# The v products' stage in pairs: two expert tiles in one VectorE or ScalarE operation

**Profile.** One profiled execution on the slowest core, in us unless ns is written; L12 is line 12 of the kernel. 1 busy time (PEld: TensorE's weight loads), 2 busy tenths in 40 slices (PEclk: granted clock), 3 DMA queues, 4 the chain that ended last, 5 costly groups with the idle time before them and its releaser, 6 DMA issues.

```text
span 2011.3 us, 27895 instructions
## 1 busy us (share of the span) xinstructions
PE 1937.0 (96%) x10341; PEld 1714.5 (85%) x10341; DVE 1489.4 (74%) x2727; ACT 719.0 (36%) x1324; POOL 481.5 (24%) x240
## 2 busy tenths in 40 slices
PE   5999998999999989999999999999999999999998
PEld 3889776889877888899999999999988888888886
DVE  5677445364475545787889999997689889899895
ACT  4110234010252243344443444444444444444443
POOL 0443202343213113100111521111222323332221
PEclk9999999999999999999999999999999999999999
DMA  6335511354212422257767688888999999999993
GB/s 253 105 106 182 172 54 48 106 191 147 63 43 73 158 80 88 72 173 255 234 225 241 231 318 297 299 296 300 412 395 401 401 400 398 400 398 401 400 375 115
DMA packets 212642, 467.99 MB, mean 233 GB/s; under 512 B 13576, under 2 KB 157120, under 8 KB 193344
## 3 DMA queue, kind: packets, MB, share of 16 engines
q1 hardware_dynamic: 194112, 332.54, 47.6%
q0 software_dynamic: 18432, 134.23, 16.9%
HBM read 412.19 MB, written 54.53 MB: 232 GB/s over the span
## 4 chain that ended last, share of the span: by engine, by line
PE 52%; DVE 2%; DMA 2%; ACT 1%; issue 0%; POOLq 0%; POOL 0%; SPq 0%; ACTq 0%; DVEq 0%
PE xin_out L2038 26%; PE xin_ps_u L1994 22%; PE xin_out L2016 4%; DMA con_raw<-in_expert_u 2%; DVE in_ulo L2156 1%; ACT in_uhi L2067 0%; DVE experts_rows L1787 0%; DVE experts_acc L1806 0%; DVE over_s_stage L2170 0%; ACT L2109 0%; ACT over_v_vhi L2074 0%; DVE over_v_vlo L2305 0%; POOLq L95 0%; POOL xin_x L2147 0%; DVE over_s_stage L2253 0%
## 5 line engine op out<-in xcount | busy, mean ns | idle before, releaser
L1780 POOL DMA_INDIRECT experts_rows<-in_expert_rows,experts_idx x128 | 247.3, 1932 | 873.2 <-DVE experts_acc L1806 738.4
L1994 PE MATMUL xin_ps_u<-con_h_hi,in_uhi 128*128 128x384 f32 x1024 | 349.0, 341 | 9.4 <-DVE in_ulo L2156 7.2
L1994 PE MATMUL xin_ps_u<-con_h_hi,in_ulo 128*128 128x384 f32 x1024 | 343.3, 335 | 0.0
L1994 PE MATMUL xin_ps_u<-con_h_lo,in_uhi 128*128 128x384 f32 x1024 | 343.3, 335 | 0.0
L2038 PE MATMUL xin_out<-over_v_vhi,xin_whi 128*128 128x512 f32 x768 | 239.1, 390 | 2.1 <-DVE xin_wlo L2307 2.0
L2038 PE MATMUL xin_out<-over_v_vhi,xin_wlo 128*128 128x512 f32 x768 | 238.8, 390 | 0.0
L2038 PE MATMUL xin_out<-over_v_vlo,xin_whi 128*128 128x512 f32 x768 | 238.5, 390 | 0.0
L2156 DVE TENSOR_TENSOR in_ulo<-con_raw,in_uhi 128x1024 fp32r<-128x1024 f32 x127 | 155.5, 1224 | 78.3 <-ACT in_uhi L2067 75.9
L488 POOL TENSOR_TENSOR weights_wlo<-con_raw,weights_whi 128x2048 fp32r<-128x2048 f32 x32 | 147.5, 4609 | 251.9 <-DVE weights_whi L561 251.9
L1994 PEld LDWEIGHTS xin_ps_u<-con_h_hi,in_uhi 128*128 128x128 f32 x1024 | 193.1, 189 | 13.7 <-DVE in_ulo L2156 11.1
L1994 PEld LDWEIGHTS xin_ps_u<-con_h_lo,in_uhi 128*128 128x128 f32 x1024 | 193.2, 189 | 0.0
(11 more groups left out here) (344 smaller groups left out, 3742.4 us busy)
## 6 DMA issues: line engine op xcount, KB each, us to landing
con_raw<-in_expert_u SPq DMA_DIRECT2D x128, 512.0 KB, 4.7
con_raw<-in_expert_v SPq DMA_DIRECT2D x128, 512.0 KB, 12.0
con_raw<-in_w_in SPq DMA_DIRECT2D x38, 1024.0 KB, 6.0
act_scratch<-in_act SPq DMA_DIRECT2D x128, 192.0 KB, 2.4
experts_hot<-act_scratch SPq DMA_DIRECT2D x128, 192.0 KB, 11.8
gate_scratch<-in_stage SPq DMA_DIRECT2D x12, 1024.0 KB, 7.1
gate_scratch<-over_s_stage SPq DMA_DIRECT2D x12, 1024.0 KB, 7.7
experts_hot<-gate_scratch SPq DMA_DIRECT2D x16, 768.0 KB, 14.1
```

Of the source, the lines that this page charges most:

```text
L1780: pool.indirect_dma_start(out=self.rows[:, r % ROWS, :], out_offset=None, in_=table, in_offset=at).then_inc(self.row_in[r % ROWS], 16)
L1994: mm = pe.matmul(ps_u[s % 2][:, 0:TD], a[s % 2][:, k, :], m[:, k, P:T], start=(i == 0), stop=(i == 3 * KD - 1))
```

**Starting point.**

| what | before |
|---|---|
| time, median of 3 runs | 2015.2 us (2012.47 to 2019.03) |
| the profiled execution: span | 2011.3 us |
| TensorE matmul busy | 1937.0 us (96%) |
| VectorE busy | 1489.4 us (74%) |
| ScalarE busy | 719.0 us (36%) |
| GpSimd busy | 481.5 us (24%) |
| HBM traffic over the span | 232 GB/s |

**Task.**

```python
def peer_ffn(h, w_query, sub_keys, expert_u, expert_v):      # h (512, 1024)
    ...                                        # 8 heads x 16 chosen of 16384 experts for each token
    act = jax.nn.gelu(jnp.einsum("td,thkd->thk", hb, expert_u[eb]), approximate=False)
    return jnp.einsum("thk,thkd->td", act * gb, expert_v[eb])
```

**Change tried.** The four-slot ring becomes two slots of a pair of tiles each. `vhi`, `vlo`, `whi`, `wlo` and `wt` hold two tiles side by side, and one operation each makes them for both tiles. The semaphores of these operations count pairs. ScalarE waits for both tiles' `v` and for TensorE to have used both tiles of the pair two back; TensorE waits once for each pair; the loads of a pair's first tile wait for the `vlo` and `wt` of the pair two back. The loads stay one for each tile, and the matmuls, the gathered rows and the u stage stay as they are.

```diff
-        whi, wlo = [[al.sb(f"{n}{i}", [P, TD], F32R) for i in range(RING)] for n in ("whi", "wlo")]
-        wt, yg = [al.sb(f"wt{i}", [P, TD]) for i in range(2)], [al.sb(f"yg{i}", [P, 512]) for i in range(4)]
+        whi, wlo = [[al.sb(f"{n}{i}", [P, 2 * TD], F32R) for i in range(RING // 2)] for n in ("whi", "wlo")]
+        wt, yg = [al.sb(f"wt{i}", [P, 2 * TD]) for i in range(2)], [al.sb(f"yg{i}", [P, 512]) for i in range(4)]
...
-                sp.wait_ge(vlo_done, n - 3)
+                if s % 2 == 0:
+                    sp.wait_ge(vlo_done, n // 2 - 1)
                 sp.dma_start(v[s], vexp[rows, :]).then_inc(v_in[s], 16)
-                sp.wait_ge(wt_done, n - 3)
+                if s % 2 == 0:
+                    sp.wait_ge(wt_done, n // 2 - 1)
                 sp.dma_start(a[s], acts[rows, :]).then_inc(a_in[s], 16)
...
-                    prepared(n)
+                    if s % 2 == 0:
+                        prepared(RING // 2 * it + s // 2)
...
-            def rounded(n):
-                s = n % RING
-                act.wait_ge(v_in[s], 16 * (n // RING + 1))
-
-                wait(act, used, n - RING + 1)
-                act.activation(vhi[s][:], v[s], ACT.Copy).then_inc(vhi_done, 1)
-                act.wait_ge(wt_done, n + 1)
-                act.activation(whi[s][:], wt[n % 2][:], ACT.Copy).then_inc(whi_done, 1)
+            def rounded(k):
+
+                for s in (2 * (k % 2), 2 * (k % 2) + 1):
+                    act.wait_ge(v_in[s], 16 * (k // 2 + 1))
+                wait(act, used, 2 * k - 2)
+                act.activation(vhi[k % 2][:], v2[k % 2], ACT.Copy).then_inc(vhi_done, 1)
+                act.wait_ge(wt_done, k + 1)
+                act.activation(whi[k % 2][:], wt[k % 2][:], ACT.Copy).then_inc(whi_done, 1)
...
-                if n > 0:
-                    rounded(n)
+                if n > 0 and n % 2 == 0:
+                    rounded(n // 2)
...
-            def weighted(n):
-                s = n % RING
-                dve.wait_ge(a_in[s], 16 * (n // RING + 1))
-                dve.wait_ge(g_in[n // RING % 2], 16 * (n // RING // 2 + 1))
-                wait(dve, wlo_done, n - 1)
-                blocks = lambda ap: ap.rearrange("p (b t) -> p b t", t=8 * G_TOK)
-                dve.tensor_tensor(blocks(wt[n % 2][:]), blocks(a[s]), g4[n // RING % 2][:, :, s * 64:(s + 1) * 64],
-                                  ALU.mult).then_inc(wt_done, 1)
-                dve.wait_ge(vhi_done, n + 1)
-                dve.tensor_tensor(vlo[s][:], v[s], as_f32(vhi[s][:]), ALU.subtract).then_inc(vlo_done, 1)
-                dve.wait_ge(whi_done, n + 1)
-                dve.tensor_tensor(wlo[s][:], wt[n % 2][:], as_f32(whi[s][:]), ALU.subtract).then_inc(wlo_done, 1)
+            def weighted(k):
+
+                i = k % 2
+                for s in (2 * i, 2 * i + 1):
+                    dve.wait_ge(a_in[s], 16 * (k // 2 + 1))
+                dve.wait_ge(g_in[k // 2 % 2], 16 * (k // 4 + 1))
+                wait(dve, wlo_done, k - 1)
+                blocks = lambda ap: ap.rearrange("p (s b t) -> p b s t", s=2, t=8 * G_TOK)
+                gates_of = g4[k // 2 % 2][:, :, i * 128:(i + 1) * 128].rearrange("p b (s t) -> p b s t", s=2)
+                dve.tensor_tensor(blocks(wt[i][:]), blocks(a2[i]), gates_of, ALU.mult).then_inc(wt_done, 1)
+                dve.wait_ge(vhi_done, k + 1)
+                dve.tensor_tensor(vlo[i][:], v2[i], as_f32(vhi[i][:]), ALU.subtract).then_inc(vlo_done, 1)
+                dve.wait_ge(whi_done, k + 1)
+                dve.tensor_tensor(wlo[i][:], wt[i][:], as_f32(whi[i][:]), ALU.subtract).then_inc(wlo_done, 1)
...
-                if n > 0:
-                    weighted(n)
+                if n > 0 and n % 2 == 0:
+                    weighted(n // 2)
```

More of the change, by code:

```diff
@@ L1568, in __init__ @@
                      for i in range(U_RING)]
+        self.pair = [slots.raw[i][:].rearrange("p k n -> p (k n)") for i in range(U_RING // 2)]
         self.u_in, self.v_in = [[al.sem(f"{n}{i}") for i in range(U_RING)] for n in ("u_in", "v_in")]
@@ L1896, in experts_block @@
         a = [hot_all[:, (RING + i) * TD:(RING + i + 1) * TD] for i in range(RING)]
+        a2 = [hot_all[:, (RING + 2 * i) * TD:(RING + 2 * i + 2) * TD] for i in range(RING // 2)]
+        v2 = [ring.pair[i] for i in range(RING // 2)]
         ss, ssum, ms, rstd = [al.sb(n, [P, 2 * ND if n == "ss" else ND]) for n in ("ss", "ssum", "ms", "rstd")]
@@ L2032, in _, with prepared @@
                     every(N_HOT0 + N_HOT + 4 * it + s, s)
-            def prepared(n):
-                pe.wait_ge(vlo_done, n + 1)
-                pe.wait_ge(wlo_done, n + 1)
+            def prepared(pair):
+                pe.wait_ge(vlo_done, pair + 1)
+                pe.wait_ge(wlo_done, pair + 1)
             kinds = ((whi, vhi), (whi, vlo), (wlo, vhi))
             product = lambda s, t, h, w, m, **flags: pe.matmul(
-                out[t][h][:], w[s][:, t * P:(t + 1) * P], m[s][:, h * 512:(h + 1) * 512], **flags)
+                out[t][h][:], w[s // 2][:, s % 2 * TD + t * P:s % 2 * TD + (t + 1) * P],
+                m[s // 2][:, s % 2 * D + h * 512:s % 2 * D + (h + 1) * 512], **flags)
             for it in pairs(pe, NEXP // RING - 1, True):
@@ L2053, in _ @@
                     for s in range(RING):
-                        if t == 0 and h == 0:
-                            prepared(NEXP - RING + s)
+                        if t == 0 and h == 0 and s % 2 == 0:
+                            prepared((NEXP - RING + s) // 2)
                         for i, (w, m) in enumerate(kinds):
@@ L2377, in experts @@
     with Alloc(nc, "over_v") as av:
-        vhi, vlo = [[av.sb(f"{n}{i}", [P, D], F32R) for i in range(RING)] for n in ("vhi", "vlo")]
+        vhi, vlo = [[av.sb(f"{n}{i}", [P, 2 * D], F32R) for i in range(RING // 2)] for n in ("vhi", "vlo")]
     with Alloc(nc, "experts") as al:
```

**After the run.** New time over old: 1.0047, so close to no change.

The changed kernel takes 2024.36 us (median of 5 runs, 2022.95 to 2025.79), the kernel before 2013.93 us (5 runs, 2012.47 to 2019.03) in the same comparison: a ratio of 1.0047, 95% interval 1.0034 to 1.0061. It is slower, by 10.4 us of medians. The profiled executions have spans of 2022.6 and 2011.3 us.

A forecast was written before the change was run, and what follows sets the result against it. TensorE was taken to set the v stage's pace, with VectorE and DMA close behind; longer waits at start and end add 5.5 us together, loads and gathered rows 2 us, giving 2023 us, range 2014 to 2042.

The forecast's parts named there:

- The gain: v stage, VectorE: three saved shares of about 153 ns, 0.46 us of a pair's 8.13, none on the path.
- The end: Last group of four tiles: needs all operands after six matmuls (1.4 us), so TensorE's wait of 1.0 becomes about 4 us.
- The start: Start of the v stage: first pair is made behind the last gelus, so TensorE waits some 2.5 us longer.
- The step that failed: Steady v stage: vhi, vlo and wlo take 5.3 us instead of 2.8 and fit under the other pair's 8.13.
- a margin of 2.8 us: Inside the v stage: 2.8 us a pair must also hold loads released in lumps and VectorE's gathered rows.
- The allowance: Inside the v stage: 2 us for lumped loads on full DMA engines and gathered rows, but could be 20 or more.

**Why the prediction was right, and the step in it that failed.**

**The main cause.** The change makes TensorE wait once where pairs begin, 3.4 us at the start of the stage, and once at its end, 4.0 us, against 1.0 and 1.0 before, and behind each of these waits TensorE runs for some microseconds at half clock, 1.6 us lost each time. With a wait of 1.6 us 69 us into the stage that is 10.2 us, where the v stage and the tail took 10.1 us longer. With the last pair alone handled one tile at a time, the stage was 5.0 us shorter in the profiled execution; with the first and the last, 6.7. By medians of all executions the kernel was then 7.9 and 5.6 us slower than the kernel before, where the change makes it 10.4 us slower.

**The gain.** It was forecast that VectorE would save 0.46 us a pair and that none of it lies on the path. The operations became 0.47 us shorter, TensorE's pace stayed at 443 matmuls in 100 us, and no time was gained: right. Two details were not: VectorE's busy time fell by only 0.2 us a pair, since its operations overlap a little, and the change shortens ScalarE too, 1919 ns for `vhi` against 2 x 1055. The Trainium skill, page "VectorE: DVE Perf Modes", section on the errata of trn2, gives (N + 151) / 0.96 ns for a float32 `tensor_tensor` add of N elements, an estimate of 1224 ns for 1024 elements and 2291 for 2048; the trace agrees for the subtractions here, with 1222 and 2290.

**The end.** Forecast: the wait of 1.0 becomes about 4, since the chain of wide operations takes 5.3 us behind the pair that frees the buffers. It became 4.01, and the chain took 5.1 us. Right.

**The start.** Forecast: 2.5 us more. It was 2.4, but the reason given, that the first pair is made late behind the last gelus, was only half of it. With the first pair made one tile at a time, the wait at the start fell from 3.37 to 1.01 us and 2.4 us of waits came back at the next pairs. With the first nine pairs made singly there was no wait in them, and 3.81 us at the first pair behind them. So going over from single tiles to pairs cost a wait at both places where it was tried, and that it comes at the start is not a matter of the gelus alone.

**The step that failed** is that the longer chain would fit under the 8.13 us of the other pair, with a margin of 2.8 us, in the whole stage up to its end. It fits only where TensorE sets the pace of the operands; there the margin is as forecast. In the kernel before the loads set it: ScalarE waited for them (85.7 us in 480) and hardly for TensorE (9.7), and the operands of the 19th tile, for one, were complete only some 2 us ahead of TensorE. A pair must wait for its second tile's `v` and activations, and then its operations take longer. With the first nine pairs made singly, the first pair behind them began at that tile: its operands came 6.0 us later than before, 4.1 for the loads and 1.9 for the wider operations, and TensorE waited 3.81 us. With the wait for the second tile's loads put into the kernel before, and nothing else, TensorE waited 2.60 us once, at the fifth tile. Neither of these two kernels made TensorE wait again till the end. In the changed kernel, counted through its trace, the operands of seven of the first nine pairs are 0.1 to 0.4 us ahead of TensorE; behind its second wait, from the tenth pair on, they are 1.9 to 2.8 us ahead. There ScalarE waits for TensorE (104.7 us), and over the whole kernel a v load lands 6.8 us after its issue instead of 12.0 (medians).

**The term that was missing** is the clock, about 3.2 us of the 10.4. That the wait itself causes it was shown by putting extra matmuls into the two waits: the clock stayed at 1.00 behind both, and from the last wait to the end of the span it took 1.6 us less. The Trainium skill, page "TensorE: Matmul & The Clock Gate", part 1, says that the clock has two levels, 1.2 and 2.4 GHz, and follows how busy TensorE has been; the trace agrees, with whole windows at 0.50 behind the long waits.

**The allowance** of 2 us for loads and gathered rows inside the stage came out at 1.6 us, one wait, in which ScalarE had waited 3.3 us for a v load; a 0.5 MB load of the residual had been issued just ahead of it, and whether that is why was not tried. VectorE did wait for the gelu between a gathered row's dot product and its sum, 22.7 us in 38 times, and none of it reached TensorE in the steady stage.

The forecast of 2023 us is close to the measured 2024.4 partly by luck: the clock's 3.2 us were missing, but the forecast started from 2015.2 us for the kernel before, which measured 2013.9 in the comparison. The forecast difference was 7.8 us, the measured one 10.4.

**What to carry to other kernels.**

Where the engine that sets the time is already busy without a break, making the engines ahead of it cheaper gained nothing here, while handing work over in larger pieces cost at each place where the pipeline is filled or drained: the last piece of data for a piece of work now decides when its first part can start. Before such a change, read how far ahead the operands are (what the preparing engine waits for: the loads, or the consumer), not only how much time a period has left. Price a wait of TensorE of some microseconds with the slow stretch behind it, and keep the first and last pieces small.

**What the runs showed of the hardware that was not expected.**

TensorE's granted clock fell to 0.50 behind waits of 2.60, 3.3 to 3.4, 3.8 and 4.0 us and cost about 1.6 us behind most of them, 2.5 behind one; behind waits of 1.98, 1.6 and 1.0 us it did not show in the windows. A saving of 1.6 us by keeping TensorE busy through the first wait was mostly given back as a wait of 1.21 us at the third pair, so even the slow stretch hid part of a delay that was coming anyway.
